# Cores 2 and 3 of a two-layer encoder step: own projection and latent preparation as one block in plain fp32

**Profile.** How to read it: one execution, slowest core, us unless ns; L and a number is a source line. 1 busy time by engine, 2 the same in 40 slices (tenths; PEclk the granted TensorE clock), 3 DMA queues, 4 the chain that set the end, 5 groups by cost and what they waited for, 6 DMA issues and landing times. The chain is left out here.

```text
span 792.6 us, 11640 instructions; the slowest of 8 cores (635.4 to 792.6 us)
## 1 busy us (share of the span) xinstructions
PE 715.1 (90%) x3682; PEld 599.8 (76%) x3682; DVE 462.6 (58%) x1134; ACT 418.9 (53%) x1192; POOL 224.8 (28%) x465
## 2 busy tenths in 40 slices
PE   3699999999999999999999997979999666789974
PEld 2478888888888888888888886858888655678863
DVE  3578767767677677677677677544333235633321
ACT  4577666656656656566566566442232136535430
POOL 0244444444444444344344343101111100000000
PEclk9899999999999999999999998999999777999998
DMA  6752112111111111111112122462420174600010
GB/s 201 211 180 64 41 34 67 38 40 61 37 52 50 37 50 54 36 50 54 50 35 66 39 65 85 125 194 77 127 63 1 62 241 134 253 1 1 1 54 29
DMA packets 49931, 60.57 MB, mean 76 GB/s; under 512 B 5696, under 2 KB 34112, under 8 KB 49856
## 3 DMA queue, kind: packets, MB, share of 16 engines
q1 hardware_dynamic: 49568, 59.16, 24.1%
q10 hardware_dynamic: 288, 0.52, 0.2%
HBM read 53.74 MB, written 5.93 MB: 75 GB/s over the span
## 5 line engine op out<-in xcount | busy, mean ns | idle before, releaser
L111 PE MATMUL core_a_pj<-core_wide_h,core_a_store 128*128 128x512 f32 x504 | 211.3, 419 | 12.8 <-DVE core_wide_l L1144 12.0
L113 PE MATMUL core_a_pj<-core_wide_h,core_a_store 128*128 128x512 f32 x504 | 201.3, 399 | 0.0
L112 PE MATMUL core_a_pj<-core_wide_l,core_a_store 128*128 128x512 f32 x504 | 200.8, 398 | 0.0
L111 PEld LDWEIGHTS core_a_pj<-core_wide_h,core_a_store 128*128 128x128 f32 x504 | 96.7, 192 | 30.9 <-DVE core_a_store L1154 13.5
L1070 ACT ACTIVATE core_a_p<-core_a_sc,core_a_nmax 128x128 f32<-128x128 f32 (+6 forms) x112 | 76.9, 688 | 72.5 <-DVE core_a_nmax L1313 69.1
L113 PEld LDWEIGHTS core_a_pj<-core_wide_h,core_a_store 128*128 128x128 f32 x504 | 96.2, 191 | 22.9
L112 PEld LDWEIGHTS core_a_pj<-core_wide_l,core_a_store 128*128 128x128 f32 x504 | 97.0, 192 | 17.6
L1420 POOL TENSOR_TENSOR core_a_roped<-core_a_xcos,core_a_xsin 128x128 f32<-128x128 f32 x112 | 76.2, 699 | 59.6 <-DVE core_a_xsin L1362 59.6
L1056 ACT ACTIVATE core_a_aT<-core_a_tr 128x512 f32<-128x512 f32 (+2 forms) x80 | 37.6, 470 | 80.8 <-PE core_a_tr L657 80.7
L1313 DVE TENSOR_REDUCE core_a_nmax<-core_a_sc 128x1 f32<-128x128 f32 (+6 forms) x112 | 77.4, 691 | 3.8
L636 PE MATMUL core_a_sc<-core_a_keys,core_a_q 128*128 128x384 f32 (+5 forms) x160 | 59.2, 375 | 2.6 <-DVE core_a_keys L1335 2.6
(11 more groups left out here) (217 smaller groups left out, 1332.2 us busy)
## 6 DMA issues: line engine op xcount, KB each, us to landing
raw<-in_w_in_a SPq DMA_DIRECT2D x62, 256.0 KB, 2.8
raw<-in_w_b SPq DMA_DIRECT2D x24, 192.0 KB, 3.7
raw<-in_w_out_a SPq DMA_DIRECT2D x16, 256.0 KB, 3.7
core_w_out_b<-in_w_out_b SPq DMA_DIRECT2D x2, 2048.0 KB, 14.8
core_oin<-in_x SPq DMA_DIRECT2D x7, 512.0 KB, 7.5
scratch_o<-core_a_og SPq DMA_DIRECT2D x56, 64.0 KB, 1.5
core_oin<-scratch_o SPq DMA_DIRECT2D x7, 512.0 KB, 5.6
core_a_p<-in_x SPq DMA_DIRECT2D x7, 512.0 KB, 4.0
```

Source lines behind the costliest of these rows:

```text
L111: pe.matmul(out, stat[0], mov[0], start=first, stop=False)
L112: pe.matmul(out, stat[0], mov[1], start=False, stop=False)
L113: return pe.matmul(out, stat[1], mov[0], start=False, stop=last)
```

**Timings so far.**

| what | value |
|---|---|
| times of three runs | 792.83, 803.75, 806.68 us; median 803.75 us |
| profiled execution, its own time | 794.86 us |
| its span (first to last instruction, slowest core, core 3) | 792.6 us |
| TensorE busy on core 3 | 715.1 us (90%) |
| VectorE, ScalarE, GpSimd busy | 58%, 53%, 28% |
| whole w_out_b load | 2 transfers of 2048 KB, 14.8 us from issue to landing (median) |
| raw chunks of w_b | 24 transfers of 192 KB, 3.7 us each |

**Task.**

```python
def _rmsnorm(x, g):
    y = xf * lax.rsqrt(jnp.mean(xf * xf, axis=-1, keepdims=True) + EPS)
    return y * g
# end of layer A: x = x + o @ w_out_a
kv_a = _rmsnorm(x, norm_kv) @ w_dkv                    # 1024 -> 256 + 64
ckv = _rmsnorm(kv_a[..., :256], norm_ckv)              # shared latent
kpe = _rope(kv_a[..., None, 256:], pos)
# layer B
h = _rmsnorm(x, norm_b)
cq, g = jnp.split(h @ w_in_b, [384], axis=-1)          # 1024 -> 384 + 1024
q = (_rmsnorm(cq, norm_cq) @ w_uq).reshape(b, s, 8, 128 + 64)
q = concat([q[..., :128], _rope(q[..., 128:], pos)])
# attention over k_nope, kpe, v from ckv @ w_ukv, then
o = o.reshape(b, s, 1024) * jax.nn.silu(g)
x = x + o @ w_out_b                                    # then a final RMSNorm
```

**Patch.** On cores 2 and 3 project_own and prepare_latent are replaced by one block, own_queries. Its matmuls with weights take unrounded fp32 operands, one product instead of three, so that no weight of it is split. The gain of the norm is put on the turned rows (scale_own, in the block before) instead of on the weights. The weights are loaded whole, by one DMA issue after another, into the place of the out-weights of layer A as soon as the last out-projection of layer A is done, instead of through the ring. The keys are doubled on GpSimd instead of on ScalarE and VectorE. The gates' matmuls are placed between the steps of the queries. On core 3 the early split of the cq weights, beside the out-projection, is dropped.

```diff
-        self.early_cq = N >= 7
-        self.words = max(2 * KC * N * P, self.cq_at + (KC * QL if self.early_cq else 0))
-        self.key_words = max(2 * N * P, KC * QL if self.early_cq else 0)
-        self.split_cq = self.early_cq and not role.shared
+        shared_cq = KC * QL if role.shared else 0
+        self.words = max(2 * KC * N * P, self.cq_at + shared_cq)
+        self.key_words = max(2 * N * P, shared_cq)
+        self.plain = None
...
+class Plain:
+    WIDE = 2 * 2 * KC * 512
+    def __init__(self, role, near, far, layer, asked):
+        OWN = len(role.own)
+        words = QL + D
+        self.y = near(layer, "own_y", [P, KC, OWN * P])
+        up = self.WIDE - KC * words
+        self.w = far(asked, "own_w", [P, KC, words], F32)
+        rest = far(asked, "own_w_uq", [P, up], F32)
+        self.uq = rest[:, 0:3 * HEADS * (P + ROPE)].rearrange("p (k n) -> p k n", k=3)
+        self.gcq = rest[:, 3 * HEADS * (P + ROPE):3 * HEADS * (P + ROPE) + 3]
+    def hold(self, kept):
+        self.cq_loaded, self.uq_loaded, self.uk_loaded = kept("own_cq_loaded"), kept("own_uq_loaded"), kept("own_uk_loaded")
+        self.g_loaded = [kept(f"own_g_loaded{u}") for u in range(2)]
+    def load(self, sp, dram, raw):
+        col = KVL + ROPE
+        for k in range(KC):
+            sp.dma_start(self.w[:, k, 0:QL], dram["w_b"][k * P:(k + 1) * P, col:col + QL]).then_inc(self.cq_loaded, 16)
+        sp.dma_start(self.gcq, dram["norm_cq"]).then_inc(self.uq_loaded, 16)
+        for k in range(3):
+            sp.dma_start(self.uq[:, k, :], dram["w_uq"][k * P:(k + 1) * P, :]).then_inc(self.uq_loaded, 16)
+        for u in range(2):
+            c0 = QL + 512 * u
+            for k in range(KC):
+                sp.dma_start(self.w[:, k, c0:c0 + 512], dram["w_b"][k * P:(k + 1) * P, col + c0:col + c0 + 512]).then_inc(self.g_loaded[u], 16)
+            if u == 0:
+                for k in range(2):
+                    sp.dma_start(raw[:, 2 * k:2 * k + 2, :].rearrange("p a n -> p (a n)"),
+                                 dram["w_ukT"][:, k * 1024:(k + 1) * 1024]).then_inc(self.uk_loaded, 16)
...
+                if plain:
+                    sp.wait_ge(y_done, 2 * N)
+                    plain.load(sp, dram, raw)
                 store_latents(N - 1)
...
+            def scale_own(t, j):
+
+                i = role.own_at.index(t)
+                gain = late.gains[:, 1, 4 * j:4 * j + 4].unsqueeze(2).to_broadcast([P, 4, P])
+                dve.tensor_tensor(plain.y[:, 4 * j:4 * j + 4, i * P:(i + 1) * P],
+                                  turn_bank(at["x", t, j]).rearrange("p (k n) -> p k n", k=4), gain, ALU.mult).then_inc(own_scaled, 1)
...
+                if plain:
+                    for j in range(2):
+                        scale_own(N - 1, j)
...
+def own_queries(nc, dram, begin, signals, spent, role, plain, pending, latents, queries, keys, gate, uv, whole, consts, ident):
...
+        uk = begin.raw[:].rearrange("p a n -> p (a n)").rearrange("p (h n) -> p h n", h=HEADS)
+        cs = begin.x[:, 8 * KVL:8 * KVL + OWN * 96].rearrange("p (t n) -> p t n", n=96)
+        cq, cqT = sb("cq", [P, QL]), sb("cqT", [P, 3, OWN * P])
+        qn, qnT, qlat = sb("qn", [P, HEADS * P]), sb("qnT", [P, HEADS, P]), sb("qlat", [P, HEADS * KVL])
+        xcos, xsin = sb("xcos", [P, 512]), sb("xsin", [P, 512])
+        roped = sb("roped", [P, HEADS, 2, ROPE])
+        kdup = sb("kdup", [P, DEEP, 2, P], F32R)
...
+        @block.sync
+        def _(sp):
+            for j, t in enumerate(role.own):
+                sp.dma_start(cs[:, j, :], dram["cs"][:, t * 96:(t + 1) * 96]).then_inc(cs_loaded, 16)
+            sp.dma_start(uv[:], dram["w_uv"].rearrange("(k p) n -> p k n", p=P)).then_inc(uv_loaded, 16)
+            if whole is not None:
+                for j in range(2):
+                    sp.dma_start(whole[:, j, :, :], dram["w_out_b"][:, j * 512:(j + 1) * 512].rearrange("(k p) n -> p k n", p=P)
+                                 ).then_inc(uv_loaded, 16)
+            for stores, value in pending:
+                wait(sp, stores, value)
+            sp.wait_ge(uv_loaded, 16 * (1 if whole is None else 3))
+        @block.tensor
+        def _(pe):
+            def latent_query(j):
+                if j == 0:
+                    pe.wait_ge(plain.cq_loaded, 16 * KC)
+                for k in range(KC):
+                    last = pe.matmul(ps[:, CQ[j], 0:QL], plain.y[:, k, rows(j)], plain.w[:, k, 0:QL], start=k == 0, stop=k == KC - 1)
+                last.then_inc(cq_done, 1)
+            def turn_cq(j):
+                pe.wait_ge(cq_copied, j + 1)
+                for k in range(3):
+                    last = pe.transpose(ps[:, j, k * P:(k + 1) * P], cq[:, k * P:(k + 1) * P], ident)
+                last.then_inc(cq_turned, 1)
+            def turn_keys(p):
+                pe.wait_ge(k_lo, p + 1)
+                wait(pe, kt_lo, p - DEEP + 1)
+                bank = 4 + p % DEEP
+                for k in range(2):
+                    pe.transpose(ps[:, bank, k * P:(k + 1) * P], ckv[:, p, k * P:(k + 1) * P], ident)
+                for k in range(2):
+                    last = pe.transpose(ps[:, bank, (2 + k) * P:(3 + k) * P], f32(kdup[:, p % DEEP, k, :]), ident)
+                last.then_inc(k_turned, 1)
+            def queries_of(j):
+                if j == 0:
+                    pe.wait_ge(plain.uq_loaded, 16 * 4)
+                    pe.wait_ge(cqT_ready, OWN)
+                    wait(pe, cq_squared, OWN)
+                else:
+                    pe.wait_ge(ql_lo, 4 * j)
+                    pe.wait_ge(rope_mul, j)
+                for c in range(3):
+                    for k in range(3):
+                        last = pe.matmul(ps[:, c, :], cqT[:, k, rows(j)], plain.uq[:, k, c * 512:(c + 1) * 512], start=k == 0, stop=k == 2)
+                last.then_inc(q_done, 1)
+            def gates(j, u, part):
+                if part[0] == 0:
+                    if j == 0:
+                        pe.wait_ge(plain.g_loaded[u], 16 * KC)
+                    if (j, u) == (0, 0):
+                        pe.wait_ge(cq_squared, OWN)
+                    wait(pe, g_ready, 2 * j + u)
+                for k in part:
+                    last = pe.matmul(ps[:, 3, :], plain.y[:, k, rows(j)], plain.w[:, k, QL + 512 * u:QL + 512 * (u + 1)],
+                                     start=k == 0, stop=k == KC - 1)
+                if part[-1] == KC - 1:
+                    last.then_inc(g_done, 1)
+            def turn_qn(j):
+                pe.wait_ge(qn_ready, j + 1)
+                pe.wait_ge(kt_lo, N)
+                wait(pe, qr_lo, 2 * j)
+                for h in range(HEADS):
+                    last = pe.transpose(ps[:, 4 + h // 4, h % 4 * P:(h % 4 + 1) * P], qn[:, h * P:(h + 1) * P], ident)
+                last.then_inc(qn_turned, 1)
+            def up(j):
+                pe.wait_ge(plain.uk_loaded, 32)
+                for h in range(HEADS):
+                    if h == 0:
+                        pe.wait_ge(qnT_a, j + 1)
+                        wait(pe, ql_lo, 4 * j)
+                    if h == 4:
+                        pe.wait_ge(qnT_b, j + 1)
+                    last = pe.matmul(ps[:, LAT[h // 2], h % 2 * KVL:(h % 2 + 1) * KVL], qnT[:, h, :], uk[:, h, :], start=True, stop=True)
+                    if h % 2:
+                        last.then_inc(ql_done, 1)
+            def turn_rotary(j):
+                pe.wait_ge(rope_done, j + 1)
+                for h in range(HEADS):
+                    if h == 4:
+                        pe.wait_ge(qnT_b, j + 1)
+                    last = pe.transpose(ps[:, 4 + h // 4, h % 4 * P:(h % 4 + 1) * P], roped[:, h, :, :].rearrange("p c n -> p (c n)"), ident)
+                    if h % 4 == 3:
+                        last.then_inc(st_turned, 1)
+            def turn_latents(j):
+                for n in range(4):
+                    pe.wait_ge(lat_a if n < 2 else lat_b, 2 * j + n % 2 + 1)
+                    for i in range(4):
+                        c0 = (4 * n + i) * P
+                        last = pe.transpose(ps[:, LAT[n], i * P:(i + 1) * P], qlat[:, c0:c0 + P], ident)
+                    last.then_inc(ql_turned, 1)
+            for j in range(OWN):
+                latent_query(j)
+            for p in range(min(N, 4)):
+                turn_keys(p)
+            turn_cq(0)
+            for p in range(4, N):
+                turn_keys(p)
+            if OWN > 1:
+                turn_cq(1)
+            for j in range(OWN):
+                if j:
+                    gates(j, 0, range(KC))
+                queries_of(j)
+                if j == 0:
+                    gates(j, 0, range(KC))
+                else:
+                    gates(j, 1, range(0, 3))
+                turn_qn(j)
+                gates(j, 1, range(0, 4) if j == 0 else range(3, 5))
+                up(j)
+                turn_rotary(j)
+                gates(j, 1, range(4 if j == 0 else 5, KC))
```

(111 more changed lines are left out.)

115 lines of the change are left out of this document (added).

**Estimate beforehand.** Unchanged cores 4 to 7 were to set the end: of 16 us saved on core 3 about 12 count, 794.9 - 12 = 783 us in an execution like the profiled one, a little more in the median: 785 us, range 777 to 797 us.

**After the run.** The kernel now needs 1.1% less time.

| | before | after |
|---|---|---|
| median | 798.29 us (4 runs, 791.64 to 806.68) | 784.16 us (4 runs, 783.12 to 786.09) |
| profiled execution, its own time | 794.86 us | 786.09 us |
| its slowest core | core 3, 792.6 us | core 2, 782.9 us |

The ratio is 0.989, with a 95% interval of 0.9851 to 0.9929: faster by 1.1%, and so within the 2% that the chances were stated for.

What follows compares the result with a forecast made beforehand.

Steps and rivals of the forecast that it cites:

- the chances: On the whole time: faster by over 2% 0.36, within 2% 0.58, slower by over 2% 0.06.
- The floor of the unchanged cores: Core 4, without changed code, ends at 780.4 us, so cutting cores 2 and 3 gives at most 12.2 us, 1.5%.
- That cores 4 to 7 would set the end: Of 16 us saved on core 3 about 12 count, giving 783 us in an execution like the profiled one.
- The price of a plain fp32 product: TensorE, merged block: 0.47 us per 512 columns against 0.69 us split; core 3's weights about 16 us instead of 24.
- The start of the block: On core 3 the replaced stretch starts at 631.0 us; the forecast gave no later start for the merged block.
- The loads as the bound: Core 3's weight loads, 14.5 MB from about 616 us at 240 GB/s, take some 60 us, landing near 676 us.
- Core 3's end: Core 3's block ends at about 678 us instead of 694.6, and the core at about 776 us.
- Core 2's end: Core 2 gets 12 to 16 us shorter, from 786.3 us to about 772 us.
- The strongest way to the other side: Merged block: late loads, lower TensorE clock, keys held by GpSimd; core 3 near 800 us, time 803 us or above.

**Why the prediction was right in its sum and wrong in several of its terms.**

The main cause of the measured outcome: in the profiled executions the slowest core before, core 3, got 15.0 us shorter (792.6 to 777.6 us), since TensorE's idle time within the replaced stretch fell from 21.6 to 3.4 us and its busy time from 44.1 to 39.7 us, against 8.0 us more of idle time at the boundary ahead of it. But only 9.7 us of that reach the slowest span and 8.8 us the time, because the next cores stand right behind it: core 2, on which the merged block is worth only about 4 us (786.3 to 782.9 us), and cores 4 to 7, whose programs are unchanged and of which the slowest ends at 777 to 781 us. With the merged block on core 3 alone core 2 ended at 782.3 to 785.8 us and the time was 788.3 to 791.1 us. In two kernels that made cores 2 and 3 faster still, to 766 to 770 us (18 of the 30 loads issued behind the boundary; three fp32r products in the place of each plain one), the time stopped at 780.3 to 782.6 us, set by cores 4 to 7.

- **The floor of the unchanged cores: right.** The prediction took core 4's 780.4 us as the least that cutting cores 2 and 3 can reach. The cores of the shared role change places from one execution to the next, but their slowest stays at 777 to 781 us.
- **That cores 4 to 7 would set the end: wrong.** For an execution like the profiled one 783 us were forecast and 786.09 us measured, with core 2 the slowest at 782.9 us. In all four executions the time was 1.4 to 5.1 us above the 781.0 to 782.2 us that cores 4 to 7 are estimated to give (their slowest span and 2.1 us). The forecast of the median, 785 us, lies near the measured 784.16 us in part by luck: its 2 us above 783 were put down to the higher times of the kernel before, and what came on top of the floor was core 2.
- **The price of a plain fp32 product: wrong.** It was read as 0.47 us for 512 columns, by dividing the busy time of the group of latent products, 26.1 us, by its count of 112. The program issues 56 such products on that core (8 heads times 7 key tiles); the count is of instructions, two for each plain product. Measured in the new block, eight products of 512 columns take 7.03 us, 0.88 us each, against 0.69 us for three fp32r ones. So what was booked as a saving of 8 us on core 3 is a cost of about 35 x 0.19 = 7 us (35 products of 512 columns), and on core 2, with twice the own rows, of 13 us. With three fp32r products in the place of each plain one, and all else kept, core 2's block fell from 81.1 to 66.6 us and core 3's from 43.1 to 38.0 us. The Trainium skill, "FP8 and Floating Point Precision", section "TensorE Precision Notes", says that true FP32 takes four passes through the array. By that rule a plain product would cost an estimated 4/3 of a split one, 1.33; the trace comes near it, with 0.88/0.69 = 1.27.
- **The start of the block: wrong.** It was left at 631.0 us on core 3. It came at 637.8 us, after 11.8 us of idle time, and on core 2 after 16.1 us: SyncE issues 30 loads ahead of the old block's last two stores, for 17.8 us on core 3 and 19.4 us on core 2, and the boundary waits for SyncE too. With 18 of the 30 issues moved behind the boundary the idle time was 3.8 us on core 3 and 4.1 us on core 2, and these cores ended at about 768 and 767 us instead of 777 and 780.
- **The loads as the bound: wrong.** They were priced at 240 GB/s, from a single large load, 60 us in all for 14.5 MB, to land near 676 us. That figure is too low for the kernel before as well: while its last large load was under way, from 669.7 to 686 us, core 3's engines moved 372 GB/s. In the changed kernel the engines moved 348 GB/s from 616 to 638 us and 388 GB/s from 638 to 657 us, at a share of about 1, and next to nothing after, so that the loads were in by about 657 us and TensorE set the block's length. The Trainium skill, "DMA: Bandwidth & Descriptors", section "Anatomy of one DMA — SWDGE (gpsimd) path", puts data movement at bytes / 436e9 for transfers issued by GpSimd; by that figure the 14.5 MB would take an estimated 33 us, and the 41 us measured for loads issued by SyncE lie nearer to it than to the prediction's 60.
- **Core 3's end: right by luck, as errors cancelled.** 776 us was forecast and 777.6 us measured. The block began 6.8 us later than assumed and TensorE needed 41 us from its first product to the last turn, where 33 to 38 us had been estimated. But the loads, which were to stretch the block to 47 us, did not, and it ended at 678.6 us where 678 had been forecast.
- **Core 2's end: wrong.** About 772 us was forecast and 782.9 us measured, 3.4 us shorter instead of 12 to 16. Two terms that were mis-sized fall on it in full: the plain products, 13 us dearer than split ones where they had been taken for cheaper, and the idle time at the boundary, 16.1 us where it had been 7.5 us. With either of them mended alone (three fp32r products for each plain one, or 18 loads issued behind the boundary) the core ended at 766 to 768 us. So core 2, and not cores 4 to 7, held the time up, by an estimated 1.4 to 5.1 us.

The strongest way to the other side, that the burst of loads comes late and the keys on GpSimd hold TensorE, did not come about: while the keys were turned (563.1 to 566.4 us on core 2) TensorE had no wait for GpSimd; the cq products ahead of them took 13.4 us, in which GpSimd doubled its first four keys. And the loads did come in time: TensorE waited for none of them once the block had begun. What did come about is the lower clock, 0.78 on core 2 and 0.77 on core 3 in the cq products, behind the wait at the boundary.

**What to carry to other kernels.**

When the slowest core is cut, read the spans of all the others first: their slowest is the least that the time can fall to. Forecast the changed cores that are not the slowest as carefully as the one that is. Divide a group's busy time by the number of products in the program, not by the count of instructions, before you compare two kinds of products. A boundary of blocks waits for every engine, the one that issues loads too: put ahead of it only the loads that the next block's first products need, and the rest behind it.

**What was not expected of the hardware.**

- SyncE took 0.59 to 0.65 us for each issue on average (30 issues in 17.8 us on core 3 and 19.4 us on core 2), and not the same for all: the three loads of w_uq, 768 KB each, took 0.46 us each, the sixteen of the gates, 256 KB each, 0.63 to 0.73 us. In the kernel before the first four issues of the old block's ring on core 3 took 1.76 us, 0.44 us each. The share of the transfer engines was 0.48 then and 0.81 to 1.04 during the 30 issues, but it was as high, 0.96 on core 3, while the w_uq loads were issued; what sets the time of an issue is not shown.
- The wait at the boundary costs more than its length. In core 2's 16.1 us of idle time the granted clock was 0.65, a mean of the upper (2.4 GHz) and lower (1.2 GHz) level, and in the 13.2 us of cq products behind it 0.78; these took 13.4/16 = 0.84 us each where 0.88 x 384/512 = 0.66 us would be their share at the full clock, about 3 us in all. The traffic of the loads is not the cause: on core 3 the products of w_uq took 7.8/9 = 0.87 us each at a granted clock of 1.00, with the transfer engines just as busy.
